# Output panels moved into the following head, and retention state updates of two pieces in one round

## The edit

It has four parts. (1) In a retention head two pieces are updated in one round, `ret_pieces`, behind granules 1 and 3: their four row quadrants of 32 rows go to four banks, T[0], T[1], OB[0] and the scores' bank. OB[0] holds the prompt output until then, so ScalarE copies that to `onb` first, with a new semaphore `rp_done`. (2) The transposes of the preceding head move from granule 6 of the first projection into `first_turns`, behind granule 1 of the second one, into OB[0] and OB[1]; the copies on ScalarE and VectorE move too. (3) The four panels of the first retention phase run inside head 4, between its two projections, with the transposes of head 3 ahead of them, and head 3's other work between the granules of head 4's first projection as in any head. The phases are written out instead of looped. (4) The panels of the first three GLA phases run inside the first head of the next phase, behind its first projection; the preceding head's transposes go between granules of that projection. On ScalarE all of the head's first exponentials come ahead of the panels' first split. Two temporary areas move. POOL no longer waits for `pst_out`, and panels inside heads collect no statistics of x.

```diff
-        out_tmp = {... "gl": carve(2580, NT, W)}
-        out_g = {... "gl": carve(4116, 2, W)}
+        out_tmp = {... "gl": carve(276, NT, W)}
+        out_g = {... "gl": carve(7444, 2, W)}
...
+        def ret_up_bank(c, i):
+            return (T, (OB[0], SC))[c % 2][i]
+        def turn_bank(kind, q, wide):
+            if kind == "rt" and not wide:
+                return OB[q]
             return (T[0], T[1], OB[0], OB[1])[q] if wide else T[q % 2]
...
+            for ph in range(2):
+                if ph == 0:
+                    ret_head(0, 0, None)
+                else:
+                    e["ret"](4, R_RT + 16, A_RT + 8, O_RT + 4, ("rt", 3, Y_RT + 6, 6), ret_panels)
                 with eng.Fori(0, 3) as hh:
                     ret_head(ph, hh + 1, ("rt", ph * 4 + hh, ph * 8 + hh * 2 + Y_RT, hh * 2))
-                out_panels("rt", ph, ("rt", ph * 4 + 3, ph * 8 + (Y_RT + 6), 6))
+            out_panels("rt", 1, ("rt", 7, 8 + (Y_RT + 6), 6))
...
+            gla_pair(0, None, None)
+            with eng.Fori(1, 3) as ph:
+                gla_pair(ph, ("gl", ph * 2 - 1, ph * 8 + (Y_GL - 4), 4), lambda: mid_panels(ph))
+            gla_pair(3, ("gl", 5, 2 * 8 + (Y_GL + 4), 4), lambda: mid_panels(3))
... POOL, out
-                if kind == "gl":
-                    pool.wait_ge(s["pst_out"], kb * 4 + (16 * (B_HEADS + 2)))
... ScalarE, ret_state
+                act.wait_ge(s["o_full"], before[1] * 2 + 1)
+                act.activation(onb[:, 0:2, :], OB[0][:, :]..., ACT.Copy).then_inc(s["rp_done"], 1)
... ScalarE, ret (the turned tiles stood ahead of split(r + 1, 3))
+                if mid:
+                    turned(before, 0)
+                    mid()
+                    r, ai = r + 4, ai + 4
                 split(r + 2, 0)
                 split(r + 2, 1)
+                if before and not mid:
+                    turned(before, 0)
... ScalarE, gla
-                act.wait_ge(s["x_added"], oi * NT + LEAD)
                 (qd, kd: four exponentials)
-                split(r + 2, 0)
+                if not mid:
+                    split(r + 2, 0)
                 (all other exponentials)
+                if mid:
+                    mid()
+                    r, ai = r + 4, ai + 4
+                    split(r + 2, 0)
+                act.wait_ge(s["x_added"], oi * NT + LEAD)
... VectorE, ret
                 split(r, 0)
+                split(r, 1)
+                if before:
+                    ret_update(before, 0)
+                    ret_update(before, 1)
+                split(r, 2)
+                split(r, 3)
+                if before:
+                    ret_update(before, 2)
+                    ret_update(before, 3)
+                split(r + 1, 0)
                 if before:
                     ret_norm(before)
... TensorE, ret_pieces(before, c), c = 0 or 2: readout as before, then
+                if c:
+                    pe.wait_ge(s["up_done"], h * (2 * CH_RT) + 2 * c)
+                else:
+                    pe.wait_ge(s["rp_done"], h + 1)
+                    pe.wait_ge(s["pst_done"], h + 1)
+                for e, k_tok in enumerate((qkr[:, 2, DK:2 * DK], kob)):
+                    for cc in (c, c + 1):
+                        for i in range(2):
+                            g0 = 32 * (2 * (cc % 2) + i)
+                            ins = mm(ret_up_bank(cc, i)[:, DVB * e:DVB * e + DVB],
+                                     k_tok[g0:g0 + 32, P * kt:P * kt + P], vb[g0:g0 + 32, 2, :])
+                            if e:
+                                ins.then_inc(s["up_full"], 1)
... TensorE, ret
-                    project(r, ai, {0: lambda: ret_prompt(before), 1: lambda: ret_piece(before, 0),
-                                    2: lambda: ret_piece(before, 1), 3: lambda: ret_piece(before, 2),
-                                    4: lambda: ret_piece(before, 3), 6: lambda: turn_out(before, 0),
-                                    7: lambda: turned(before)})
+                    project(r, ai, {0: lambda: ret_prompt(before), 1: lambda: ret_pieces(before, 0),
+                                    3: lambda: ret_pieces(before, 2)})
...
+                if mid:
+                    turn_out(before, 0)
+                    mid()
+                    r, ai = r + 4, ai + 4
                 def first_turns():
+                    if before and not mid:
+                        turn_out(before, 0)
                     turn(0)
                     turn(1)
+                def last_turn():
+                    turn(2)
+                    if before and not mid:
+                        turned(before)
```

More of the change, by code:

```diff
@@ L493, in gmlp, with out @@
                 products(ai + 3, ug, lambda t: wz[:, t, :])
-            def out(kind, pn, kb, r, ai, yi, oi, last, before):
+            def out(kind, pn, kb, r, ai, yi, oi, last, before, behind=False):
                 layer = int(kind == "gl")
@@ L762, in out @@
                     return
+                if behind:
+                    before = None
                 if kind == "rt" and before:
@@ L776, in out, with ret @@
                 split(r, 3)
-            def ret(h, r, ai, oi, before):
+            def ret(h, r, ai, oi, before, mid):
                 split(r, 0)
@@ L784, in ret @@
                 split(r, 3)
[L785 to L792, removed]
+                splits(r + 1)
                 for t in range(NT):
@@ L1116, in gmlp, with out @@
                 silu(h * NT, lambda t: wz[:, t, :], lambda t: acc[:, t, :])
-            def out(kind, pn, kb, r, ai, yi, oi, last, before):
+            def out(kind, pn, kb, r, ai, yi, oi, last, before, behind=False):
                 split(r, 0)
-                if kind != "gm" and not (isinstance(pn, int) and pn == 0):
+                if not behind and kind != "gm" and not (isinstance(pn, int) and pn == 0):
                     dve.drain()
@@ L1186, in ret @@
                 split(r + 1, 2)
-                if before:
+                split(r + 1, 3)
+                if mid:
                     turned(before, 0)
-                split(r + 1, 3)
                 dve.drain()
@@ L1207, in ret @@
                     dve.tensor_tensor(o[:, :, 1, :], o[:, :, 1, :], sv[:, :, 1, :], ALU.add).then_inc(s["rot_done"], 1)
-                splits(r + 2)
+                if mid:
+                    mid()
+                    r, ai = r + 4, ai + 4
+                split(r + 2, 0)
+                if before and not mid:
+                    turned(before, 0)
+                for j in range(1, NSLOT):
+                    split(r + 2, j)
                 dve.wait_ge(s["qkT_full"], h * NT + NT)
@@ L1577, in ret_prompt, with ret_pieces @@
                 pe.wait_ge(s["qm_done"], h + 1)
-            def ret_piece(before, c):
+            def ret_pieces(before, c):
                 h, kt = before[1], c // 2
[L1583 to L1602, removed]
@@ L1604, in ret @@
-            def ret(h, r, ai, oi, before):
+                pe.wait_ge(st_in[c], h * 16 + 16)
+                pe.wait_ge(st_in[c + 1], h * 16 + 16)
+                for b in (0, 2, 4, 6, 1, 3, 5, 7):
+                    g0, half = 32 * (b // 2), DVB * (b % 4)
+                    ins = mm(OB[1][g0:g0 + 32, 0:DVB], qmask[:, kt, b, :], state[c + b // 4][:, half:half + DVB],
+                             False, c >= 2)
+                if c == CH_RT - 2:
+                    ins.then_inc(s["o_full"], 1)
```

107 lines of the change are left out of this document (66 added, 41 removed).

## The computation

```python
# retention, one head: q, k, v of a block, state S (256 x 256 per stream)
scores = einsum('td,sd->ts', q, k) * decay
o = scores @ v + (q * q_dec) @ S
S_new = s_dec * S + (k * k_dec).T @ v
yb = rms_norm(o) * silu(zb)
# GLA, one head, b = cumsum of the gates, state 256 x 512 per stream
o = tril((q*exp(b)) @ (k*exp(-b)).T) @ v + (q*exp(b)) @ S
S_new = exp(b_end) * S + (k * exp(b_end - b)).T @ v
# each layer
x = x + gate * (concat(heads) @ w_out)
```

## The kernel as it stood

| | |
|---|---|
| median of 3 runs | 3006.6 us (3006.24 to 3009.78) |
| profiled execution | 3006.17 us |
| span of its instructions | 3004.4 us |
| TensorE busy | 2852.5 us, 95% |
| VectorE busy | 1514.7 us, 50% |
| ScalarE busy | 1080.3 us, 36% |
| POOL busy | 556.8 us, 19% |
| mean granted TensorE clock | 0.981 |
| read and written in HBM | 460.29 MB and 60.96 MB |

### Profiler output for the unedited kernel

One profiled execution on the slowest core, in us unless ns is written; L12 is line 12 of the kernel. 1 busy time (PEld: TensorE's weight loads), 2 busy tenths in 40 slices (PEclk: granted clock), 3 DMA queues, 4 the chain that ended last, 5 costly groups with the idle time before them and its releaser, 6 DMA issues. The chain is left out here.

```text
span 3004.4 us, 41963 instructions
## 1 busy us (share of the span) xinstructions
PE 2852.5 (95%) x13344; PEld 2156.8 (72%) x13344; DVE 1514.7 (50%) x2049; ACT 1080.3 (36%) x1433; POOL 556.8 (19%) x669
## 2 busy tenths in 40 slices
PE   6789999999999999999998899999999999999997
PEld 2257777777887777877776477778777877687766
DVE  5775444544445444444445645454545444544544
ACT  5574332433232222222222643324342424233421
POOL 2030003000311112211013302131203111321123
PEclk9899999999999999999999999999999999999999
DMA  8876454645455544554444736544645454555553
GB/s 295 277 245 199 157 172 151 215 155 179 152 172 158 164 157 130 168 157 142 153 150 154 240 111 219 174 156 147 212 138 184 149 189 148 190 174 162 168 176 133
DMA packets 303019, 523.54 MB, mean 174 GB/s; under 512 B 33041, under 2 KB 131473, under 8 KB 301945
## 3 DMA queue, kind: packets, MB, share of 16 engines
q1 hardware_dynamic: 261570, 389.19, 40.3%
q0 software_dynamic: 41280, 132.20, 13.6%
HBM read 460.29 MB, written 60.96 MB: 173 GB/s over the span
## 5 line engine op out<-in xcount | busy, mean ns | idle before, releaser
L926 DVE TENSOR_TENSOR wlo<-raw,whi 128x1024 fp32r<-128x1024 f32 x733 | 907.5, 1252 | 948.6 <-ACT whi L641 940.2
L641 ACT ACTIVATE whi<-raw 128x1024 fp32r<-128x1024 f32 x733 | 769.0, 1057 | 1391.9 <-PE acc L1364 1290.3
L1364 PE MATMUL acc<-whi,hT_hi 128*128 128x512 f32 x2496 | 996.0, 399 | 4.5 <-issue 2.0
L1364 PE MATMUL acc<-whi,hT_lo 128*128 128x512 f32 x2496 | 975.4, 391 | 0.0
L1364 PE MATMUL acc<-wlo,hT_hi 128*128 128x512 f32 x2496 | 974.8, 391 | 0.0
L1364 PEld LDWEIGHTS acc<-whi,hT_hi 128*128 128x128 f32 x2496 | 469.9, 188 | 144.3 <-issue 45.1
L1364 PEld LDWEIGHTS acc<-whi,hT_lo 128*128 128x128 f32 x2496 | 469.9, 188 | 100.7
L1364 PEld LDWEIGHTS acc<-wlo,hT_hi 128*128 128x128 f32 x2496 | 470.6, 189 | 94.3 <-issue 1.0
L1364 PE MATMUL acc<-whi,yT_hi 128*128 128x512 f32 x768 | 306.0, 398 | 5.6 <-DVE yT_lo L1052 4.2
L1364 PE MATMUL acc<-wlo,yT_hi 128*128 128x512 f32 x768 | 303.7, 395 | 0.0
L1364 PE MATMUL acc<-whi,yT_lo 128*128 128x512 f32 x768 | 303.1, 395 | 0.0
(11 more groups left out here) (195 smaller groups left out, 1974.8 us busy)
## 6 DMA issues: line engine op xcount, KB each, us to landing
raw<-in_w_in_e SPq DMA_DIRECT2D x448, 256.0 KB, 3.0
raw<-in_w_mod SPq DMA_DIRECT2D x384, 256.0 KB, 3.6
raw<-in_w_in_o SPq DMA_DIRECT2D x384, 256.0 KB, 3.0
out<-state POOLq DMA_DIRECT2D x96, 512.0 KB, 3.5
raw<-in_w_out_e SPq DMA_DIRECT2D x128, 256.0 KB, 3.4
state<-in_state_gla POOLq DMA_DIRECT2D x64, 512.0 KB, 5.4
raw<-in_w_out_o SPq DMA_DIRECT2D x128, 256.0 KB, 3.6
work<-gate_rows POOLq DMA_DIRECT2D x64, 256.0 KB, 4.5
```

What stands on the lines that cost most here:

```text
L641: act.activation(whi[jj][:, :, :], raw[jj][:, :, :], ACT.Copy).then_inc(s["hi_ready"], 1)
L926: dve.tensor_tensor(wlo[jj][:, :, :], raw[jj][:, :, :], whi[jj][:, :, :].bitcast(F32), ALU.subtract).then_inc(s["lo_ready"], 1)
L1364: return pe.matmul(out, lhsT, rhs, start=start, stop=stop, skip_group_check=True)
```

## Forecast, written ahead of the run

TensorE, busy 95% of the span, was taken to bound the kernel. Gains of 28.8 (six retention heads), 16.3 (head 4 panels), 20.5 (GLA panels) and 4.0 us (head 7) sum to 69.6, giving 2937 us, range 2927 to 2954.

## Measured

Change in run time: -2.5%.

| | before | after |
|---|---|---|
| median | 3006.42 us (3004.93 to 3009.78) | 2930.26 us (2928.4 to 2932.06) |
| profiled execution, span | 3006.17 us, 3004.4 us | 2932.06 us, 2930.5 us |
| mean granted clock | 0.981 | 0.985 |

The ratio is 0.9745, with a 95% interval of 0.9728 to 0.9762: 76.2 us faster by the medians, 73.9 by the spans of the profiled executions; the one profiled after is the slowest of its four. The forecast was 2937, with a range of 2927 to 2954.

What follows compares the result with a forecast made beforehand.

Steps and rivals of the forecast that it cites:

- What bounds the kernel: Whole kernel: TensorE, busy 95% of the span; time is won only in its waits, lower clock and small work.
- Part one: Retention heads: two rounds of state updates replace four bursts, each head loses two bursts, 2.5 us.
- part two: Retention heads: moving the transposes removes the wait for POOL, 2.16 us, plus 0.1 us, per head.
- two wide places: Wide panels behind heads 3 and 7: the rounds save some 4.8 us in each.
- two at a time: Rival, state-update rounds: quadrants run only in twos, 16 rounds cost 1.07 us more each, 2954 us; chance 0.07.
- the wait goes along: Rival, moved transposes: the 2.16 us wait remains in six heads and head 4, 15 us, 2952 us; chance 0.05.
- Part three: First retention phase's four panels moved into head 4: the stretch falls from 127.58 to 111.3 us, gain 16.3 us.
- The cover on VectorE: Panels in head 4: VectorE's work before its split takes 11 us against 13, leaving 2 us, the thinnest cover.
- Part four: Three sets of GLA panels moved into the next pair's first head: 6.8 us gained each, 20.5 us in all.
- The cover of 3.4 us: Panels in GLA heads: the late split work ends 3.4 us before TensorE needs it.
- Part five: Head 7, whose panels stay wide: transposes come 4.8 us earlier, less a clock cost; 4.0 us taken, bounds 3 and 5.

Runs made afterwards that it cites:

- The rounds alone: The kernel before with only the two four-quadrant rounds in place of four bursts, transposes and panels in their old places: 2971.63 us, ratio 0.9883.
- the move alone: The kernel before with only the transposes moved behind granule 1 of the second projection: 2992.34 us, ratio 0.995.
- the kernel with the late stores: The kernel after; at head 7 and the last GLA head, norm and products precede the last updates, two stores follow the panel's gate-row transfers: 2923.94 us, ratio 0.9726.

## Afterwards

### Why the prediction was right, and where it was off

**What bounds the kernel.** Right: the gain lies in what TensorE waited for, in the restarts of small bursts, and in the clock behind waits, but for 1.3 us of scatter (below). The sum was 4.3 us short of the 73.9 of the spans, a little in nearly every term, and 2930.26 lies at the lower edge of the forecast's own 2930 to 2944.

**Part one and part two, per head.** The sum, 4.8, is right (4.95); the split of it is not. I gave the move of the transposes the whole wait of 2.16 us and the rounds only their bursts. The rounds alone shorten that wait by 1.45 us, because the last pieces stand a granule earlier, and the move alone takes it all. Together they can take it only once. That the sum came out right all the same is luck as much as working: it had the wait in one place. My expectation for the rounds alone was 10 us off for it, all of it in the six heads, which saved 25.0 us and not 15.2. The two wide places gave the 4.8 us each that I had for them: there the rounds bring the transposes nearer to the prompt (1133.41 to 1156.27, 22.86, against 27.70). The price of a round, 1.07 us by the GLA rows, measured 1.08; the rival "two at a time" is out, and so is "the wait goes along", since no transposes wait in their new place.

**Part three.** 16.75 against 16.3. The cover on VectorE was to be 2 us; its first split ends at 1178.3 (three splits from 1177.07 take 3.49 us), and TensorE comes to it at 1180.1 (three granules behind 1167.87), so it is 1.8. Taking the panels back costs only 12.3 us by the medians: the other 4.4 of this place are the rounds', which would be won in a wide panel too.

**Part four.** 7.2, 7.6 and 7.5 a set against 6.8. The term was mis-sized a little: a granule in a long row takes 4.09 us and not 4.10, which is 0.2 for 16, and the first set of before, from which I took the price, is the cheapest of the three by 0.3 to 0.6. The other 0.2 is open. The cover of 3.4 us is real: 2.8 us more on ScalarE cost nothing.

**Part five.** The wait was 6.42 where I had 6.5, and the place 22.80 behind the prompt where I had 22.9. What I took off for the clock (1.7 at most, 0.8 in the sum) was not paid on balance: 4.85 was gained. The clock did fall to half behind the wait, for 10.2 us from 1523.3, but at head 7 in the kernel before it was at half for about as long, in three spells (granted clock 0.88 from 1548 to 1590).

**Not predicted.** 1.3 us in the modulation of layer 1, where nothing was changed. From its first wait for a split to the first GLA prompt matmuls are 150.2 us before and 148.8 after, and in the profiles of the other kernels, with the same code there, 147.6 to 150.6. So it is scatter.

### What to carry to other kernels

A wait that two edits could each remove is counted once, and an experiment with one edit alone shows whose it is. When a step is moved ahead on one queue, follow what comes behind it on that queue as far as the next transfer that someone needs: here a store that was issued late took its landing along. And follow it in every place that runs the edited code, not only in the one that it is meant for: the larger loss stood in head 4. Work put into a loop's middle was free here as long as each feeding engine kept its distance to TensorE, counted on its own queue; two runs, one with a delay below that distance and one above, tell whether the count is right.

### What was unexpected of the hardware

With the wait of 6.42 us at head 7 (from 1521.1) the granted clock was at half for 10.2 us (1523.3 to 1533.5), 6 us of it behind the end of the wait. The spells at the waits of about 5 us lasted 3.4 to 6.8 us. In the kernel with the late stores a wait of 2.48 us, with one of 1.31 behind the transposes, was enough: the matmuls started 0.43 us apart for 3 us. The waits of 2.09 us in the heads of the kernel before left the clock at 1.00. Four row quadrants of float32 records into four banks started within 0.02 us of each other, and within 0.04 in the other order of the calls.
